# A fixed list that sets the order of attention and convolution pieces, in one inference step of a hybrid encoder

## The edit

Seventy-five convolution pieces and the attention pieces are no longer drawn by `spread`, but by a string of 189 letters: g draws from attention, c from convolution. The pieces themselves, their number and the order within each generator stay as they were.

```diff
         run(pre_final_b(wv))
         gla = gla_gen(wv)
-        spread([(gla, 114), (conv, 75)])
+
+        order = ("ccgccggcgggggcggccggggcgcgccgcggcgcggggcggcgcgccggggcgcggcccggc"
+                 "ggggccgggcgcggccgggcgccggcgggccggcgggcgcgcggcccgggcgggcgcggccgg"
+                 "gcggcgccggggccggcgcggcggcgcgcggcggcgccggcccggcccggggggggcggcgcg")
+        for c in order:
+            next(gla if c == "g" else conv, None)
+        run(gla)
+        run(conv)
         held.clear()
```

## The program it belongs to

```python
z = h @ w_in
q, k, v, g, a, cb, cc, ch, ga, gb = split(z)
# attention branch: blocks of frames, a state S carried from block to block
o = einsum(scores(q, k, decay), v) + (q * exp(bcum)) @ S      # scores are causal
S = exp(blast) * S + einsum(k * exp(blast - bcum), v)
o = o * rsqrt(mean(o * o) + EPS) * gla_norm_g * silu(g)
y_a = o @ w_gla_out
# convolution branch: width 3 along the frames, channel by channel
u = cc * ch
conv = u[t-2] * conv_w[0] + u[t-1] * conv_w[1] + u[t] * conv_w[2] + conv_b
y_b = (cb * conv) @ w_conv_out
merged = sigmoid(ga) * y_a + sigmoid(gb) * y_b
```

## Baseline

| | before |
|---|---|
| median of 3 executions | 1403.17 us (1401.9 to 1572.58) |
| profiled execution, time | 1399.6 us |
| profiled execution, span of the slowest core | 1398.1 us |
| TensorE busy in the span | 1316.2 us (94%) |
| VectorE, ScalarE busy | 683.8 us (49%), 495.6 us (35%) |
| granted TensorE clock of the slowest core, mean | 0.979 |
| TensorE's share of the chain of work that ended last | 72% |

### One profiled run, no edit

How to read it: one execution, slowest core, us unless ns; L and a number is a source line. 1 busy time by engine, 2 the same in 40 slices (tenths; PEclk the granted TensorE clock), 3 DMA queues, 4 the chain that set the end, 5 groups by cost and what they waited for, 6 DMA issues and landing times.

```text
span 1398.1 us, 22494 instructions; the slowest of 8 cores (1392.6 to 1398.1 us)
## 1 busy us (share of the span) xinstructions
PE 1316.2 (94%) x7564; PEld 687.1 (49%) x7564; DVE 683.8 (49%) x1250; ACT 495.6 (35%) x1094; POOL 113.1 (8%) x212
## 2 busy tenths in 40 slices
PE   1589999999899999899999999999999999999997
PEld 1245445444555555454445554555555445555443
DVE  2588676445566567633233337932223552222486
ACT  2577274423455455411212116951111001111233
POOL 2001001010000000111111110020000011000000
PEclk9689999999999999999999999999999999999999
DMA  9837313032222222374443559052231007221222
GB/s 205 191 121 187 56 16 66 11 61 57 38 39 39 35 43 42 65 107 60 69 69 54 76 76 269 19 83 39 31 46 31 0 12 101 33 45 31 61 113 105
DMA packets 60811, 98.01 MB, mean 70 GB/s; under 512 B 22710, under 2 KB 25670, under 8 KB 60700
## 3 DMA queue, kind: packets, MB, share of 16 engines
q0 software_dynamic: 29840, 54.06, 26.2%
q1 hardware_dynamic: 30860, 42.52, 10.0%
HBM read 136.04 MB, written 10.25 MB: 105 GB/s over the span
## 4 chain that ended last, share of the span: by engine, by line
PE 72%; ACT 9%; DVE 8%; issue 6%; DMA 5%; DVEq 0%; ACTq 0%; POOL 0%; POOLq 0%; SPq 0%
PE psum L477 70%; ACT sb_arena L460 5%; DVE sb_arena L463 3%; DMA sb_wring<-wfm 3%; ACT sb_tmpB L460 2%; PE psum L480 2%; DVE sb_arena L471 2%; DVE sb_tmpB L471 1%; DMA sb_wring<-w_in 1%; ACT sb_rstd L460 1%; DVE sb_arena L727 1%; DMA sb_arena<-xm 1%; DVE sb_arena L467 0%; DVE sb_arena L474 0%; DVEq L171 0%
## 5 line engine op out<-in xcount | busy, mean ns | idle before, releaser
L477 PE MATMUL psum<-sb_arena,sb_wring 128*128 128x384 bf16 (+4 forms) x4480 | 836.3, 345 | 16.9 <-DVE sb_arena L474 11.6
L477 PEld LDWEIGHTS psum<-sb_arena,sb_wring 128*128 128x128 bf16 x4480 | 431.3, 98 | 396.6 <-issue 54.3
L477 PE MATMUL psum<-sb_wring,sb_arena 128*128 128x512 bf16 (+2 forms) x1596 | 349.3, 377 | 2.8 <-DMA sb_wring<-w_in 1.8
L460 ACT ACTIVATE sb_tmpB<-psum 128x384 f32<-128x384 f32 (+1 forms) x264 | 139.6, 532 | 593.7 <-PE psum L477 567.2
L463 DVE TENSOR_TENSOR sb_arena<-psum,sb_tmpB 128x384 bf16<-128x384 f32 (+5 forms) x238 | 137.0, 580 | 302.1 <-PE psum L477 282.9
L477 PEld LDWEIGHTS psum<-sb_wring,sb_arena 128*128 128x128 bf16 (+1 forms) x1596 | 155.8, 99 | 181.8 <-issue 5.7
L446 POOL DMA_DIRECT2D sb_wring<-wfm x144 | 77.8, 546 | 852.9 <-PE psum L477 737.4
L463 DVE TENSOR_TENSOR sb_tmpB<-psum,sb_tmpB 128x384 f32<-128x384 f32 (+2 forms) x80 | 47.8, 598 | 166.4 <-PE psum L477 166.2
L460 ACT ACTIVATE sb_arena<-sb_arena 128x1024 bf16<-128x1024 f32 (+3 forms) x64 | 68.2, 1067 | 78.8 <-DVE sb_arena L463 63.1
L460 ACT ACTIVATE sb_arena<-psum 128x256 bf16<-128x256 f32 (+7 forms) x151 | 73.7, 500 | 59.5 <-PE psum L477 35.2
L463 DVE TENSOR_TENSOR sb_arena<-psum,sb_arena 128x512 f32<-128x512 f32 (+2 forms) x106 | 72.7, 686 | 35.8 <-PE psum L477 35.6
(11 more groups left out here) (100 smaller groups left out, 548.5 us busy)
## 6 DMA issues: line engine op xcount, KB each, us to landing
sb_wring<-wfm POOLq DMA_DIRECT2D x144, 256.0 KB, 6.8
sb_arena<-xm SPq DMA_DIRECT2D x29, 512.0 KB, 10.0
sb_arena<-xp SPq DMA_DIRECT2D x16, 512.0 KB, 15.4
ym<-sb_arena SPq DMA_DIRECT2D x16, 512.0 KB, 2.6
sb_wring<-w_ffn_out POOLq DMA_DIRECT2D x22, 256.0 KB, 4.7
sb_wring<-w_in POOLq DMA_DIRECT2D x16, 256.0 KB, 10.1
sb_wring<-w_mod POOLq DMA_DIRECT2D x16, 256.0 KB, 7.0
sb_wring<-w_o POOLq DMA_DIRECT2D x8, 256.0 KB, 9.3
```

The lines of the kernel that those rows point to most:

```text
L460: return P.op("act", lambda e: e.activation(out=out, in_=in_, func=func, **kw), reads=reads, writes=writes)
L477: return P.op("pe", lambda e: e.matmul(out, lhsT=lhsT, rhs=rhs, start=start, stop=stop), reads=reads, writes=writes)
```

## A guess before measuring

TensorE was taken to bound the stage, so only its idle time and the clock lost after it could be won. The terms -17 + 10 = -7 us gave 1396 us, between 1383 and 1412 us.

## On the chip

Change in run time: -0.88%.

With the fixed list the kernel takes 1388.96 us (median), against 1402.54 us for the kernel before. The ratio is 0.9912, with a 95% interval of 0.9896 to 0.9928: about 0.9% faster, or 12.3 us by the ratio. One of the four executions behind each median was several per cent longer at a lower granted clock; the ratio leaves such executions out. The profiled span of the slowest core fell from 1398.1 to 1386.5 us.

A forecast was written before the change was run, and what follows sets the result against it.

The forecast's parts named there:

- The ceiling: Most the change could win in the stage: 13.7 us of TensorE idle time plus 8 us of clock, about 22 us or 1.6%.
- What would go: Long convolution waits at chunk ends just behind A, whose last eviction queues on VectorE behind F: 17 of 22 us won.
- What would come: S directly behind the second V in 13 of 16 full steps, TensorE waiting 0.8 us each for ScalarE's copy: 10 us.
- the strongest slower case: ScalarE stands behind the taps when V ends: 13 waits of about 1.5 us plus clock, 45 us against 17, 1431 us.
- The sum: Whole kernel: 17 us won and 10 us lost, -7 us in all, giving 1396 us.

## Looking back

### Why the prediction was near, and which steps failed

The largest single cause of the result that a run shows is the place of two convolution pieces against F, the output step of attention on VectorE. In the even order (that of `spread`) the last piece of a chunk twice came just behind F; its eviction, which empties its PSUM bank, then queued on VectorE behind F, which waited for ScalarE's norm, and the next chunk's first piece found no free bank for about 3.6 us, twice. With these two pieces alone drawn one place earlier, and everything else in the even order, the kernel took 1390.89 us, a ratio of 0.9933 to the kernel before; the whole list gave 0.9912.

In the mean of the eight cores the list made the stage 20.3 us shorter and the rest of the kernel 5.8 us longer. The two pieces alone made the stage 9.5 us shorter, and the list's order in the drain alone (the end of the stage, where the attention pieces run out) 6.5 us. The other 4.3 us, if such shares add up, lie at the start of the stage and at its shorter waits, which no run took by themselves.

Point by point:

- **The ceiling, 22 us from 13.7 us of idle time and 8 us of clock: held.** The stage shortened by 20.3 us. The idle time fell from 13.7 to 2.4 us, and a wait at the start of the stage, ahead of the stretch that was summed, from 1.59 to 0.49 us. What is left of the gain, 20.3 - 11.3 - 1.1 or some 8 us, is an estimate of what the clock gave back, near the 8 us of the sum. The slow matmuls at the start of the stage stayed: there 24 take 6.32 us with the list, and soon after 24 of that shape take 4.07 us.
- **What would go, 17 us, through chunk ends behind F and through the drain: right in kind, some 3 us too small.** Moving the two pieces alone won 0.67%, over 9 us. The list's drain alone removed 4.4 us of waits (2.62, 0.58 and 1.21 us), and the stage became 6.5 us shorter by it.
- **What would come, 10 us from S waiting for the second V: this step failed.** It held that S, the state and output products, reads the `vtm` that the V (value projection) just ahead of it has filled. It does not: in `gla_gen` V works on tile `a = at(step)`, and S on `b = at(step - 1)`, whose V ran one step earlier. The trace after shows S starting right behind sixteen V matmuls with no idle time, at 353.23 us. The trace before shows the same pair without a wait at 349.93 us; the even order had it in four of the 16 full steps, the list has it in 13. The cost is zero, and the strongest slower case, 1431 us, which made each of these waits longer, had no ground.
- **What came instead was not foreseen: a wait behind the stage.** With the list, ScalarE stood idle for 12.47 us before a sigmoid, until a small store of the convolution cache had landed, since that store was read out of one of the four buffers that the sigmoid writes in turn; TensorE stood for 5.1 us and then ran at half speed. With buffers of their own for these stores the list took 1380.2 us instead of 1389.0 us, so 8.8 us had been lost there.
- **The sum, -7 us against -13.6 us by the medians and -12.3 us by the ratio, came near by luck, through errors that nearly cancel:** 10 us were charged for a wait that does not exist, nothing for one of 8.8 us that does, and what would go was some 3 us too small.

The drain of the list brings the late wait: with the list's order in the drain only, the kernel had it too (4.8 us on the slowest core) and won just 0.13%. Why the store lands so late with the list is argued and not shown. The 128 KB stores of the state were issued ahead of it, from 574.30 us, five microseconds after a burst of weight loads had begun at 569.34 us; they took 14.2 us to land (median), where in the kernel before they were issued at 584.95 us, just ahead of the burst (585.02 us), and took 5.0 us. The Trainium skill ("DMA: Bandwidth & Descriptors", section "Issuing engines are not separate DMA queues") says that DMAs issued from different engines run on the same 16 DMA engines and interleave. The landing times agree with that; no run here took the burst away. Another reason is as open: the small store was issued at 581.75 us by the same engine, SyncE, behind the state's stores, and no run separates the two.

The same two pieces cost less in the list than in the even order. Putting them back behind F in the list cost 4.1 us, with waits of 1.86 and 2.16 us, where the even order paid 9.6 us for them. Only the second of these waits came from an eviction behind F. The first was A, the scores of the next tile, waiting for VectorE's state update without the eight matmuls that had run ahead of it.

### What to carry to other kernels

When two instruction streams share in-order engines and a small ring of PSUM banks, look at the eviction that frees the bank of the next waiter, and at what stands ahead of it in its engine's order; moving two pieces by one place each took off 9.5 us here, nearly half of the 20.3 us that a whole new order took off the stage. Before pricing a wait, read which tile or step each piece works on: in a pipelined loop, pieces that stand side by side need not depend on each other, and the trace before may already hold the pair. When two profiles show different cores, compare a stage core by core before saying where time was lost. After a gain, look behind the stage for waits on buffers that a slow store still reads.

### What the runs showed of the hardware

The same wait was followed by a fall of the clock on some cores and not on others. In the list with the last pieces of two chunks put back behind F, TensorE waits on all eight cores for 1.86 us at the first of these chunk ends and for 2.15 to 2.17 us at the second. Behind the second wait the slowest core (core 4) takes 3.56 us for eight matmuls; core 0, in the same run, takes 1.89 us, their time at the full clock:

```profile
453.29 1.89 PE L477 MATMUL psum<-sb_wring,sb_arena 128*128 128x512 bf16 x8 [2.16 <-DVE sb_arena L474]
```

Taken over the 4 us behind the wait, the granted clock was 0.57 on core 4 and 1.00 on the seven others. Behind the wait of 1.86 us it was 0.57 to 0.66 on four cores and 1.00 on the other four. In the kernel before it was 1.00 on all eight cores behind the waits of 1.20 and 1.44 us, 0.57 to 0.64 on all eight behind the wait of 2.62 us, and behind the first wait of 3.65 us 0.50 to 0.67 on seven and 1.00 on one. Each of these is a mean over the two levels, 1.2 and 2.4 GHz. So what a wait of about 2 us costs in clock can't be read from one core.

And a store of 8 KB held its buffer for over 12 us (issued at 581.75 us, the next writer at 594.67 us) next to eleven weight loads of 256 KB and four state stores of 128 KB.
